# Layer 2's expert down weights of pairs 4 to 24: issued by ScalarE instead of SyncE

### Which function is being tuned?

```python
gates = route(x.reshape(-1, d), w_router, router_bias)   # 8 of 64 experts for each token
hid = jax.nn.silu(jnp.einsum('btd,edf->btef', xt, w_gate)) * jnp.einsum('btd,edf->btef', xt, w_up)
routed = jnp.einsum('btef,efd->btd', hid * gt[..., None], w_down)
x = layer_norm(DEEPNORM_ALPHA * x + routed + shared, ln3_g[l], ln3_b[l])
```

### What was edited?

In layer 2, SP leaves out every unit of down (`m % 3 == 2`) of pairs 4 to 24, and with it the wait ahead of it. ACT gets a function `load_down`, and calls it behind the second of its two evictions of the down product of pair p: it issues the two transfers of down of pair p + 3 into the unit that pair p's down has just been read from. It waits for nothing of its own: the eviction in front of it has waited on `down_filled[1]`, the semaphore that SP waited on. For that, the loop over ACT's bodies 1 and 2 is written out in layer 2. Down of pairs 1 to 3 and of pairs 25 to 32 stays with SP, as does all of layer 1.

```diff
@@ SP: the loop over units
                     for m in range(0 if j else LONG, UNITS * RING_USES):
+                        if l == DEPTH - 1 and m % 3 == 2:
+                            continue
                         wait_place_read(l, order_of(l, j, m), base)
@@ ACT
+                e_down = w_down.rearrange("l e (p k) d -> (l e) p k d", k=2)
+
+                def load_down(p):
+
+                    u = in_ring(l, 3 * p + 2)
+                    for i in range(2):
+                        act.dma_start(unit[u][:, i * SLOT // 2:(i + 1) * SLOT // 2],
+                                      e_down[bass.ds(l * EXPERTS + 2 * p + i, 1)].rearrange("o p k d -> (o p) (k d)")
+                                      ).then_inc(slot_loaded[u], 16)
+
-                def expert_body(body, j):
+                def expert_body(body, j, following=None):
...
                             act.copy(out_hi[:, half * BANK:(half + 1) * BANK], work[1 + half][:, :]
                                      ).then_inc(hi_ready[half], 1)
+                        if following is not None and following + q < LONG_BODIES * BODY_PAIRS:
+                            load_down(following + q)
                         if k == 2 and early:
                             take_gated(3, batch + (b + 2))
...
-                with act.Fori(0, LONG_BODIES - 1) as i:
-                    expert_body(act.snap(base + i), 0)
+                if l < DEPTH - 1:
+                    with act.Fori(0, LONG_BODIES - 1) as i:
+                        expert_body(act.snap(base + i), 0)
+                else:
+                    for j in range(LONG_BODIES - 1):
+                        expert_body(snap(act, base + j), j, j * BODY_PAIRS + LONG // 3)
...
-                expert_body(snap(act, base + (LONG_BODIES - 1)), LONG_BODIES - 1)
+                expert_body(snap(act, base + (LONG_BODIES - 1)), LONG_BODIES - 1,
+                            (LONG_BODIES - 1) * BODY_PAIRS + LONG // 3 if l == DEPTH - 1 else None)
```

### What does the profiler show before the change?

How to read it: one execution, slowest core, us unless ns; L and a number is a source line. 1 busy time by engine, 2 the same in 40 slices (tenths; PEclk the granted TensorE clock), 3 DMA queues, 4 the chain that set the end, 5 groups by cost and what they waited for, 6 DMA issues and landing times.

```text
span 1627.6 us, 19740 instructions
## 1 busy us (share of the span) xinstructions
PE 1587.0 (98%) x7997; PEld 892.6 (55%) x7997; DVE 384.2 (24%) x827; ACT 304.6 (19%) x608; POOL 69.1 (4%) x88
## 2 busy tenths in 40 slices
PE   9999999999999999999999999999999999998996
PEld 7878868574333453333358788585733333433331
DVE  2222221052222211222221232212622111222213
ACT  2022002131222111112120230121422111211211
POOL 2000020020000000000020000201100000000000
PEclk9999999999999999999999999999999999999998
DMA  9246444568999999999993363418799999999996
GB/s 344 92 168 246 137 149 160 194 231 327 421 420 421 421 412 416 421 421 418 413 388 119 137 251 130 139 68 341 282 414 421 420 422 421 421 420 421 421 413 252
DMA packets 116267, 509.96 MB, mean 313 GB/s; under 512 B 8642, under 2 KB 16964, under 8 KB 74196
## 3 DMA queue, kind: packets, MB, share of 16 engines
q1 hardware_dynamic: 115616, 508.59, 78.7%
q0 software_dynamic: 224, 0.12, 0.0%
q10 hardware_dynamic: 340, 0.02, 0.0%
HBM read 507.64 MB, written 1.05 MB: 313 GB/s over the span
## 4 chain that ended last, share of the span: by engine, by line
PE 85%; SPq 8%; DMA 5%; DVE 2%; issue 1%; ACT 1%; DVEq 0%; ACTq 0%
PE work L890 40%; PE work L1357 22%; PE work L1414 11%; SPq L666 6%; PE work L1245 4%; PE moe_sum L1286 4%; DMA arena<-in_w_up 2%; DMA ring<-in_w_xk 2%; DMA ring<-in_w_up 1%; PE moe_sum L1224 1%; SPq L626 1%; PE work L1383 1%; PE work L1252 0%; PE work L948 0%; PE work L1057 0%
## 5 line engine op out<-in xcount | busy, mean ns | idle before, releaser
L1357 PE MATMUL work<-ring,arena 128*64 128x512 f32 x1456 | 335.8, 593 | 5.8 <-DMA ring<-in_w_up 5.7
L890 PE MATMUL work<-XT,ring 128*128 128x256 f32 (+1 forms) x1408 | 280.5, 360 | 1.3 <-DVE arena L1956 1.3
L890 PEld LDWEIGHTS work<-XT,ring 128*128 128x128 f32 x1408 | 247.6, 190 | 32.6 <-issue 3.0
L1357 PEld LDWEIGHTS work<-ring,arena 128*64 128x64 f32 x1456 | 107.4, 137 | 210.4 <-issue 200.1
L1414 PE MATMUL work<-ring,hidden 128*64 128x512 f32 x736 | 168.1, 598 | 2.1 <-DVE hidden L2166 2.1
L1357 PE MATMUL work<-arena 128*64 128x512 f32 x576 | 141.7, 593 | 2.2 <-DMA arena<-in_w_up 2.1
L2173 DVE TENSOR_TENSOR out_lo<-work,out_hi 128x512 fp32r<-128x512 f32 x128 | 88.6, 692 | 230.6 <-ACT out_hi L1690 230.6
L890 PE MATMUL work<-ring,arena 128*128 128x512 f32 (+1 forms) x336 | 140.4, 577 | 0.0
L2162 DVE SCALAR_TENSOR_TENSOR hidden<-hidden,slot_gate,work 128x256 f32<-128x256 f32 x64 | 30.7, 480 | 407.1 <-ACT hidden L1684 407.1
L1690 ACT CAST out_hi<-work 128x512 fp32r<-128x512 f32 x128 | 75.0, 586 | 236.5 <-PE work L1414 226.9
L890 PEld LDWEIGHTS work<-ring,arena 128*128 128x128 f32 x336 | 63.7, 190 | 71.7 <-issue 65.1
(11 more groups left out here) (234 smaller groups left out, 1280.8 us busy)
## 6 DMA issues: line engine op xcount, KB each, us to landing
ring<-in_w_down SPq DMA_DIRECT2D x92, 1024.0 KB, 17.5
ring<-in_w_gate SPq DMA_DIRECT2D x90, 1024.0 KB, 17.5
ring<-in_w_up SPq DMA_DIRECT2D x90, 1024.0 KB, 19.5
arena<-in_w_gate SPq DMA_DIRECT2D x34, 1024.0 KB, 17.0
arena<-in_w_up SPq DMA_DIRECT2D x34, 1024.0 KB, 19.2
arena<-in_w_down SPq DMA_DIRECT2D x32, 1024.0 KB, 16.9
ring<-in_w_in SPq DMA_DIRECT2D x28, 1024.0 KB, 13.2
ring<-in_w_mix_out SPq DMA_DIRECT2D x8, 1024.0 KB, 12.5
```

The lines of the kernel that those rows point to most:

```text
L890: mm = pe.matmul(dst, a, b, start=(k == 0), stop=(k == len(pairs) - 1))
L1357: mm = pe.matmul(work[0][rows, :], gathered_pair(b, c, k)[:, rows], w, start=(c == 0), stop=(c == KC - 1))
```

### How fast was the old version?

| | |
|---|---|
| median of 3 runs | 1630.64 us (1629.36 to 1631.67) |
| the profiled execution | 1629.37 us, its span 1627.6 us |
| PE busy | 1587.0 us, 98% of the span |
| ACT busy | 304.6 us, 19% |
| moved from device memory | 507.64 MB, 313 GB/s over the span |
| the experts of layer 2 | from 1166.5 us to about 1616 us of the span |
| last PE work | ends at 1616 us, then the last normalization and the store |

### What happened to the run time?

Run time stayed within half a per cent, up by 0.17%.

The changed kernel takes 1631.7 us (median of 12 runs, 1630.31 to 1634.96), the kernel before 1629.4 us beside it (12 runs, 1628.82 to 1632.14): a ratio of 1.0017 [1.001, 1.0025], 2.3 us slower by the medians. (A ratio here is an estimate from all runs of both kernels, with its 95% interval; it can differ from the quotient of the medians, by up to 0.0011 in this document, and with 1.0017 the difference would be 2.8 us.) The profiled execution took 1631.70 us, its span is 1629.9 (before: 1627.6). The forecast was 1633.2, built on a median of before of 1630.64; on 1629.4 the same sum gives 1632.0.

What follows compares the result with a forecast made beforehand. DMA engines, never resting from about 1180 us, were taken to bound the kernel; 0 (SP) + 0 (ACT) + 2.6 (order, start's 0.3 included) on 1630.64 gave 1633.2 us, own range 1630.6 to 1634.4, whole range 1629.0 to 1637.6.

Steps and rivals of the forecast that it cites:

- SP freed of 42 issues: SP's queue, layer 2: dropping 21 waits and 42 issues of 0.4 us gains 0, as DMA engines never idle.
- two issues on ACT: Between second eviction and next silu: 0.6 to 0.9 us a pair, covered by ACT's 6.28 us idle, so 0.
- start of the stage: At 1179.40 us, ACT's first issue comes 0 to 0.6 us later and delays everything behind; 0.3 us taken.
- order, at pair 23: Down on ACT's queue overtakes gate and up, which land 9.0 us later; with the start's 0.3, pair 23 starts at 1477.7.
- at pair 24: Pair 24 starts 12.83 us after pair 23, at 1490.5 instead of 1483.36 us: PE 7.2 us late.
- given back in pairs 30 to 32: PE's existing waits there, 1.39 + 0.72 + 1.42 + 1.08 us, absorb 4.61 us of the lag.
- at pair 32: PE is 7.2 - 4.6 = 2.6 us late there and keeps that to the end.
- ACT held: Rival: SP's full queue holds ACT's issues 7.16 us, silu late in pairs 20 to 23; +6.1, 1636.7 us; chance 0.08.
- the case that the cover goes: If ACT's idle before the silu no longer covered its issues: silu late, then DVE's product and PE's transpose; no size given.
- in order of issue: Rival: DMA engines serve transfers in issue order whatever the queue; only the start moves, +0.3, 1630.9 us; chance 0.17.
- two queues move more: Rival: two queues raise DMA throughput over the stage; +1.1 at the best stretch's rate, beyond that perhaps 1627 us; chance 0.07.
- two queues cost throughput: Rival: changing queues costs 2.1% while down is under way, 1180 to 1490 us; 4.4 more, +7.0, 1637.6 us; chance 0.15.

Runs made afterwards that it cites:

- allact: Kernel before with ACT issuing all weights of pairs 9 to 24 on its one queue, SP again from pair 25: 1642.98 us, 1.007.
- early: Changed kernel with ACT issuing down of pairs 4 to 12 only, SP the rest: 1629.68 us, 0.9992 against the kernel before.
- the second comparison: The unaltered changed kernel measured again beside the kernel before: 1633.69 against 1629.25 us, 1.0021.
- late: Changed kernel with ACT issuing down of pairs 13 to 24 only: 1631.6 us, 1.0006 against the kernel before.
- half: Changed kernel with ACT issuing only the first 1 MiB of each down of pairs 4 to 24, SP the second: 1630.36 against 1629.78 us, 1.0001.
- control: Changed kernel with ACT's loop still written out but SP issuing everything: 1629.76 against 1630.28 us for the kernel before, 0.9995.
- stop20: Changed kernel with ACT issuing down of pairs 4 to 20 only, SP those of 21 to 24: 1629.51 against 1629.25 us, 1.0004.

### Why the prediction held, step by step

| step | forecast | measured |
|---|---|---|
| SP freed of 42 issues | 0 | 0: 420 GB/s as before |
| two issues on ACT | 0.6 to 0.9 us, covered | 0.82 us, three times of 21 1.35 to 1.83, covered |
| start of the stage | +0.3 us | 0 from the change; 1.0 from the clock, by chance |
| order, at pair 23 | 9.0 + 0.3 us late | 9.5 |
| at pair 24 | 7.2 | 7.2 |
| given back in pairs 30 to 32 | 4.6 | 5.5 |
| at pair 32 | 2.6 | 1.6 |
| granted clock | not in the sum | 0 or 1.7 at pair 23 |

**The issues on ACT** are read from the changed kernel's timeline of ACT, after pair 1 and after pair 20:

```profile
1180.36 0.59 ACT L1702 CAST out_hi<-work 128x512 fp32r<-128x512 f32 x1 [1.13 <-PE work L1416]
1180.37 1.35 ACTq L1678 DMA_DIRECT2D ring<-in_w_down  x2
...
1447.71 0.58 ACT L1702 CAST out_hi<-work 128x512 fp32r<-128x512 f32 x1 [1.13 <-PE work L1416]
1447.72 0.82 ACTq L1678 DMA_DIRECT2D ring<-in_w_down  x2
1456.22 0.38 ACT L1696 ACTIVATE hidden<-work 128x256 f32<-128x256 f32 x1 [7.93 <-PE work L1359]
```

Of the 21 issues 18 took 0.82 us, three 1.35, 1.51 and 1.83, and behind all of them ACT was idle for 5.08 us or more before the silu. The issue begins 0.01 us after the eviction begins, not after its 0.59 us. So the start's 0.3 us was nothing; of the two ends that I named, 0 and 0.6, the lower held. The rival "ACT held" falls by the second group: SP's queue beside it holds transfers that need 26 to 29 us, and ACT's two issues take 0.82 us. Held by its own queue, ACT did delay the silu and PE behind it, as the prediction describes it for the case that the cover goes; that happened in allact, by 3.29 us.

**The order** was the step that carried the forecast, and it was right in place and size. Pair 23 came 9.5 us late for 9.3. (One figure beside it has a slip: from 1460 to 1478 us the engines move 7.2 MiB at 421 GB/s, not over 14; the third that 2 MiB are said to take fits the 7.2.) The place of the onset was not quite right: I had named pairs 19 to 23 for waits, and they begin at pair 18. The rivals "in order of issue" (0) and "two queues move more" are out by the lag and by the unchanged 420 GB/s; "two queues cost throughput" is out by the same number, and by early, where nine pairs' downs go through ACT's queue at no cost that the runs can tell.

The Trainium skill, page "DMA: Bandwidth & Descriptors", section "Queues, rings and completion order", says that a DMA engine takes turns between the queues that have work. The trace agrees: 51.7 and 48.5% for the two. By it the forecast gave 9.96 us at pair 23; measured 9.5, between that and the 9.0 taken. The same page's section "Issuing engines are not separate DMA queues" says that transfers issued by different engines share the same 16 DMA engines, and the trace agrees as well, in the rate. That only issue time changes hands does not follow from it: the order changed too, and it cost 7.2 us at pair 24.

**What becomes of it.** The DMA engines did not run dry, as forecast: SP's next issue after the gap comes at 1519.18 in the changed kernel (1511.00 before), and its two transfers land a median of 12.9 us later:

```profile
ring<-in_w_down SPq DMA_DIRECT2D x2, 1024.0 KB, 12.9
```

The mis-sized term is what pairs 30 to 32 give back: I added their idle times, 4.61 us, and the lag fell by 5.5, from 7.07 at pair 30 to 1.57 at pair 32. So 1.6 us were left at pair 32 where the sum has 2.6. At each wait somewhat more is lost than the idle that the row shows: in the changed kernel the second half of pair 30 follows the first by 1580.89 - 1577.46 = 3.43 us, in the kernel before, with its wait of 1.39, by 1574.39 - 1569.35 = 5.04, 1.61 us more.

**The sum** of +2.6 us met a measured +2.3 in the first comparison, but not by its own parts alone; that it came so near is in part luck, and the second comparison gave +4.4. Order left 1.6 us at pair 32, of which 1.3 reach the end of the span (the second half of pair 32 took 3.84 us in the kernel before and 3.60 here). The other 1.0 in the profiled execution is the clock at 835 us, which belongs to no kernel. Over all 20 runs of the changed kernel the times lie in two bunches, nine from 1629.86 to 1631.70 us (mean granted clock 0.995 to 0.997) and eleven from 1632.86 to 1634.96 (0.994, once 0.995). The lower bunch has its median at 1630.73, some 1.4 us above before's 1629.3 to 1629.4, but that sets the better part of one kernel against all of the other. At the same mean clock, 0.997, the second comparison has two runs of the changed kernel, 1629.86 and 1630.58 us, and seven of before with a median of 1628.64: 1.6 us, as order alone would have it. The two profiles, 1629.9 and 1633.0 us, show one of each: of their 3.1 us, 1.1 arose before the stage and 1.7 in pair 23's matmuls. That the other ten runs of the upper bunch lost the clock at the same place is only argued, from their mean clock; late's profiled execution, 1634.37 us at 0.994, did lose it there (8.78 us in pair 23). What is shown is why such a fall can hurt more here: in half the lag of 4.1 us at pair 24, fall included, was gone at pair 32, and in the changed kernel's second profile the 9.1 exceeded what pairs 30 to 32 can give back, and 3.5 were left. The forecast had nothing for the clock, whose stretch stood at 1.00 in the earlier trace rows.

No version tried beats the kernel before: early, control, stop20 and half cannot be told from it.

### What carries over to other kernels?

In a stage that is bound by its transfers, as here, giving a part of them to a second queue added no bytes per microsecond; it only changed their order, because each loaded queue got half. So whatever is needed first must not stand in the queue with the backlog while later data goes through the other, and a hand-over between queues did the same damage once more. An engine that has work of its own should not fill the queue that it issues on: held there, it is late with its work (3.29 us of PE's time in allact). A lag counts only beyond the waits that come later, but it also uses them up, and then the next disturbance reaches the end.

### What did the runs show of the hardware?

- Two queues loaded at once shared the DMA engines 51.7 to 48.5% (1456 to 1459 us, 418 GB/s); over 1179 to 1500 us they moved 420 GB/s, the rate of one queue alone.
- A full queue held its own engine (ACT's single issues took 1.85 to 3.07 us in allact, two of SP's 7.16 us in the earlier trace rows) and with it the work of that engine (the silu of pair 22 in allact came 3 us late), but not the neighbour: ACT's two took 0.82 us beside SP's backlog.
- An issue behind an eviction on ACT began 0.01 us after the eviction began, not after its 0.59 us.
- After two waits of 2.1 us, one at each of two pairs, the granted clock fell to 0.50 in the second profile of the changed kernel, in half and in late, and stayed at 1.00 in the changed kernel's first; where it fell, 32 matmuls took 8.78 instead of 7.09 us. During a wait of 15 us it stood at 0.50 from 1490 to 1498 us, and the next 32 took 9.67.
- A fall ahead of a wait for a transfer cost nothing: with pair 22 at 8.78 us, the wait of pair 23 was 0.38 us instead of 2.08.
